# Attention values by pairs of heads in two column strips, and the MLP's normalised half first

**Profiler page.** How to read it: one execution, slowest core, us unless ns; L and a number is a source line. 1 busy time by engine, 2 the same in 40 slices (tenths; PEclk the granted TensorE clock), 3 DMA queues, 4 the chain that set the end, 5 groups by cost and what they waited for, 6 DMA issues and landing times.

```text
span 2483.4 us, 25328 instructions
## 1 busy us (share of the span) xinstructions
PE 2189.6 (88%) x10527; PEld 1654.5 (67%) x10527; DVE 1194.3 (48%) x1490; ACT 811.9 (33%) x998; POOL 241.3 (10%) x200
## 2 busy tenths in 40 slices
PE   1999989899999969999759999997999996799992
PEld 0587765388886547777637766645888844677771
DVE  0293234232322468887556622524223235788883
ACT  1123423010000137777432244211000012577771
POOL 2132010100000020000021301002000000100002
PEclk9999989999999969999979998998999996899996
DMA  7225330211124369999641334011021133799983
GB/s 267 88 88 203 136 145 1 102 52 68 35 102 153 110 233 373 381 381 377 244 168 68 131 122 158 9 68 51 35 102 68 54 125 119 277 378 386 381 338 144
DMA packets 113877, 417.13 MB, mean 168 GB/s; under 512 B 7768, under 2 KB 9928, under 8 KB 89056
## 3 DMA queue, kind: packets, MB, share of 16 engines
q1 hardware_dynamic: 89056, 329.27, 35.7%
q0 software_dynamic: 19920, 68.31, 7.4%
q10 hardware_dynamic: 4784, 17.87, 1.8%
HBM read 378.89 MB, written 36.54 MB: 167 GB/s over the span
## 4 chain that ended last, share of the span: by engine, by line
PE 71%; DVE 16%; ACT 6%; issue 3%; DMA 3%; SPq 0%; ACTq 0%; PEldq 0%; POOL 0%; DVEq 0%; POOLq 0%
PE ps L645 60%; DVE expert_low L1827 7%; ACT expert_high L1364 2%; PE ps L760 2%; PE ps L656 2%; PE ps L773 2%; DVE x_low L1833 2%; DMA ring_lo<-in_w_mod_dram 1%; ACT branch L1397 1%; ACT x_high L1369 1%; DVE work L1852 1%; DVE hidden_low L1839 1%; DVE work L1595 1%; PE ps L911 1%; PE ps L761 1%
## 5 line engine op out<-in xcount | busy, mean ns | idle before, releaser
L1827 DVE TENSOR_TENSOR expert_low<-ring_lo,expert_high 128x2048 fp32r<-128x2048 f32 x192 | 432.9, 2285 | 26.9 <-ACT expert_high L1364 26.9
L1364 ACT ACTIVATE expert_high<-ring_lo 128x2048 fp32r<-128x2048 f32 x192 | 367.3, 1915 | 158.7 <-PE ps L645 133.1
L645 PE MATMUL ps<-ring_lo,hT 128*128 128x512 f32 (+1 forms) x800 | 314.5, 552 | 12.5 <-ACT hT L1198 12.3
L645 PEld LDWEIGHTS ps<-ring_lo,hT 128*128 128x128 f32 x800 | 150.9, 191 | 164.1 <-issue 160.4
L645 PE MATMUL ps<-expert_high,x_high 128*128 128x512 f32 x512 | 207.5, 405 | 9.6 <-DVE expert_low L1827 9.6
L645 PE MATMUL ps<-branch,ring_lo 128*128 128x320 f32 x768 | 214.4, 432 | 0.0
L645 PE MATMUL ps<-expert_high,x_low 128*128 128x512 f32 x512 | 201.9, 394 | 0.0
L645 PE MATMUL ps<-expert_low,x_high 128*128 128x512 f32 x512 | 200.9, 392 | 0.0
L1313 ACT ACTIVATE work<-ps 128x640 f32<-128x640 f32 x48 | 33.7, 703 | 501.7 <-PE ps L645 501.7
L645 PE MATMUL ps<-h_hi,w_hi 128*128 128x320 f32 x768 | 186.2, 324 | 1.7 <-issue 1.7
L645 PEld LDWEIGHTS ps<-branch,ring_lo 128*128 128x128 f32 x768 | 143.6, 190 | 53.3
(11 more groups left out here) (272 smaller groups left out, 3195.6 us busy)
## 6 DMA issues: line engine op xcount, KB each, us to landing
ring_lo<-in_w_gate_dram SPq DMA_DIRECT2D x64, 1024.0 KB, 8.4
ring_lo<-in_w_up_dram SPq DMA_DIRECT2D x64, 1024.0 KB, 7.1
ring_lo<-in_w_down_dram SPq DMA_DIRECT2D x64, 1024.0 KB, 7.5
ring_lo<-in_w_in_dram SPq DMA_DIRECT2D x26, 2048.0 KB, 7.9
ring_lo<-in_w_mod_dram SPq DMA_DIRECT2D x24, 2048.0 KB, 13.0
y_dram<-branch ACTq DMA_DIRECT2D x32, 512.0 KB, 8.9
ring_lo<-in_w_out_dram SPq DMA_DIRECT2D x4, 2048.0 KB, 8.9
work<-mod_dram POOLq DMA_DIRECT2D x12, 512.0 KB, 9.0
```

What stands on the lines that cost most here:

```text
L645: return pe.matmul(out, lhsT, rhs, start=(k == 0), stop=(k == n - 1))
L1364: A(e_high[n % HIGH], e_raw[n % RAW], ACT.Copy).then_inc(ec_a.sem, 1)
L1827: TT(out=e_low[n % RAW], in0=e_raw[n % RAW], in1=e_high[n % HIGH].bitcast(F32), op=ALU.subtract).then_inc(el_v.sem, 1)
```

**Timings so far.**

| What | Time |
|---|---|
| Three timed runs | 2484.94 us median |
| The profiled execution | 2485.23 us, its span 2483.4 us |
| Busy over the span: TensorE / VectorE / ScalarE / GpSimd | 88% / 48% / 33% / 10% |
| Stretch 214 to 341 us (attention, first layer) | TensorE busy 123.85 of 127.00 us, granted clock 0.96 |
| In it, GpSimd's two additions to hT (128x2560) | 5.587 us each, the second from 219.03 us |
| In it, a 512-column record of a score matmul (62 of them) | 0.641 us mean |
| Stretch 341 to 424 us (retention) | TensorE busy 77.18 of 83.00 us, granted clock 0.95 |
| Stretch 424 to 486 us (MLP products) | TensorE busy 61.60 of 62.00 us, granted clock 1.00; the last product ends at 485.60 us |
| Stretch 486 to 510 us (norm, spatial products, turns) | TensorE busy 9.65, VectorE 20.05, GpSimd 12.42 of 24.00 us, granted clock 0.72 |
| The same stretches of the second layer | begin at 1417.5, 1546, 1628 and 1690 us, the last ends at 1714 us |

**Reference program.**

```python
k_all = jnp.concatenate([ka, k_ctx.astype(ka.dtype)], axis=1)
v_all = jnp.concatenate([va, v_ctx.astype(va.dtype)], axis=1)
att = block_attention(qa, k_all, v_all)          # softmax(q k^T / sqrt(d)) v
...
def chunk_mlp(u, v, w_s, b_s, g_norm):
    B, S, _ = u.shape
    vn = rms_norm(v, g_norm).reshape(B, S // BLOCK, BLOCK, N_MLP_GROUPS, MLP_GC)
    f = jnp.einsum('gij,bnjgc->bnigc', w_s, vn) + b_s.T[None, None, :, :, None]
    return u * f.reshape(B, S, MLP_W).astype(u.dtype)

cm = chunk_mlp(jax.nn.gelu(mu), jax.nn.gelu(mv), lw['w_spatial'], lw['b_spatial'], lw['mlp_norm'])
mix = (jax.nn.sigmoid(g_att) * jnp.einsum('bsc,cd->bsd', att, lw['w_att_o'])
       + jax.nn.sigmoid(g_ret) * jnp.einsum('bsc,cd->bsd', ret, lw['w_ret_o'])
       + jax.nn.sigmoid(g_mlp) * jnp.einsum('bsc,cd->bsd', cm, lw['w_mlp_o']))
```

**Modification.** In attention, scores run two units ahead. VectorE divides the exponentials by their sum before they are turned. Values are made for two heads at once, head i in output partitions 0 to 63 and head i+4 in partitions 64 to 127, with V as the stationary operand and the turned probabilities moving; the result is already channel by token, so the turn of the attention output is gone, and the output weights are loaded in the matching order of rows. The two modulation groups inside attention start at units 14 and 26. In the MLP the v half comes first, and its norm, spatial products, gating and turns are interleaved with the products of u; GpSimd's subtraction for the low part goes tile by tile, and the first three splits of gate weights lie among the gatings.

```diff
-                 ("gr", 0), ("mu", 1), ("mv", 3),
+                 ("gr", 0), ("mv", 1), ("mu", 3),
```

TensorE, attention:

```diff
                 def turn_probs(u):
-                    w(pe, e_a, l, u + 1)
+                    w(pe, nm_v, l, u + 1)
                     if u >= 1:
                         w(pe, pt_a, l, u)
...
+                def values(v):
+                    tt = v // 4
+                    w(pe, pt_a, l, 2 * v + 2)
+                    if v >= 2:
+                        w(pe, at_a, l, v - 1)
...
                     for c in range(nk):
...
-                        i = mm(ps[:, 6 + tt % 2, h * DH:(h + 1) * DH], probT[u % 2][:, c * P:(c + 1) * P], v, c, nk)
-                    i.then_inc(pv_p.sem, 1)
-
-                def turn_att(tt):
...
+                        for a in range(2):
...
+                            i = mm(ps[a * DH:(a + 1) * DH, 6 + v % 2, 0:P], val, probT[a][:, c * P:(c + 1) * P], c, nk)
+                            if c == nk - 1:
+                                i.then_inc(pv_p.sem, 1)
...
                 for u in range(NU):
-                    if u + 1 < NU:
-                        score(u + 1)
...
+                    if u + 2 < NU:
+                        score(u + 2)
+                    if u >= 2 and u % 2 == 0:
+                        values(u // 2 - 1)
                     turn_probs(u)
-                    if u >= 1:
-                        values(u - 1)
-                    if u >= 11 and (u - 11) % HQ == 0:
-                        turn_att((u - 11) // HQ)
```

TensorE, MLP:

```diff
+                mlp_product(0, "mv", 0)
+                turn_ret(NT - 1)
+                for tt in range(1, NT):
+                    mlp_product(0, "mv", tt)
...
                 for tt in range(NT):
...
+                    mlp_product(1, "mu", tt)
+                    spatial(tt)
                     if tt >= 1:
                         turn_cm(tt - 1)
-                turn_cm(NT - 1)
...
+                        if n == 0:
+                            turn_cm(NT - 1)
```

ScalarE, attention:

```diff
                 for u in range(NU):
...
+                    take_probs(u)
+                    if u + 2 < NU:
+                        exp_unit(u + 2)
...
+                        take_att((u - 3) // 2)
```

VectorE, attention:

```diff
+                def norm_probs(u):
+                    n = 640 if u // HQ < NS else P
+                    w(V, e_a, l, u + 1)
+                    step.do(V.reciprocal(recip[:, u:u + 1], psums[:, u:u + 1]))
+                    TS(out=prob[u % 2][:, 0:n], in0=prob[u % 2][:, 0:n], scalar1=recip[:, u:u + 1], scalar2=None,
+                       op0=ALU.mult).then_inc(nm_v.sem, 1)
...
+                row_max(0)
+                row_max(1)
+                norm_probs(0)
+                for u in range(1, NU):
+                    if u + 1 < NU:
+                        row_max(u + 1)
+                    norm_probs(u)
```

VectorE, MLP:

```diff
-                for n in range(3):
-                    split_gate(n)
...
+                    w(V, m_a, l, NT + tt + 1)
...
+                    if 1 <= tt < NT - 1:
+                        split_gate(tt - 1)
```

GpSimd, MLP:

```diff
-                w(G, m_p, l, 2 * NT)
-                for n in range(2):
-                    part = slice(n * 4 * T, (n + 1) * 4 * T)
-                    G.tensor_tensor(out=h_lo[:, part], in0=hT[:, part], in1=h_hi[:, part].bitcast(F32),
-                                    op=ALU.subtract
+                for tt in range(NT):
+                    w(G, m_p, l, NT + tt + 1)
+                    low, high = (m.rearrange("p (k t) -> p k t", k=KD)[:, :, tok(tt)] for m in (h_lo, h_hi))
+                    G.tensor_tensor(out=low, in0=h3[:, :, tok(tt)], in1=high.bitcast(F32), op=ALU.subtract
```

More of the change, by code:

```diff
@@ L48 @@
 QK_TURNS = ((0,), (1, 2), (3,), (4, 5))
-MOD_TURNS = {2: 1, 4: 2}
+MOD_TURNS = {14: 1, 26: 2}
 DEST, N_OVER, E_OVER = NTAB, NTAB + 2 * NT, NTAB + 2 * NT + 1
@@ L256, in planned @@
         def planned(key, s):
-            use_of[key], slot_of[key] = uses[s], s
-            uses[s] += 1
+            n = 2 if key[1] == "o0" else 1
+            use_of[key], slot_of[key] = uses[s] + n - 1, s
+            uses[s] += n
             plan.append(key)
@@ L311, in trunk @@
         pt_p = signal("probs_turned", 40)
+        nm_v = signal("probs_normed", 40)
         pt_a = signal("probsT_ready", 40)
         pv_p = signal("pv_done", 40)
-        at_v = signal("att_ready", NT)
-        at_p = signal("att_turned", NT)
-        at_a = signal("attT_ready", NT)
+        at_a = signal("attT_ready", 20)
         kd_g = signal("kdec_ready", 8)
@@ L341, in trunk @@
         hh_v = signal("h_high_parts", 1)
-        hl_g = signal("h_low_parts", 2)
+        hl_g = signal("h_low_parts", NT)
         wg_v = signal("gate_split", 24)
@@ L432, in last_read @@
             z = {"q": (z_p, 2 * NT - 1), "kv": (z_p, 2 * NT), "qr": (z_p, 3 * NT), "kr": (z_p, 4 * NT),
-                 "vr": (z_p, 5 * NT), "gr": (gr_p, NT), "mu": (m_p, NT), "mv": (m_p, 2 * NT),
+                 "vr": (z_p, 5 * NT), "gr": (gr_p, NT), "mv": (m_p, NT), "mu": (m_p, 2 * NT),
                  "out0": (w_p, 2 * NT - 1), "out1": (w_p, 2 * NT)}
@@ L457, in source @@
                 l, name = key
-                if name[0] == "o" and name[1] != "u":
-                    return rows(I[("w_att_o", "w_ret_o", "w_mlp_o")[int(name[1])]][l]), 4, D
+                if name in ("o1", "o2"):
+                    return rows(I["w_ret_o" if name == "o1" else "w_mlp_o"][l]), 4, D
                 if name[:3] == "out":
@@ L499, in _ @@
                         sp.wait_ge(*last_read((key[1], guest[s])))
+                    held[s] = key
+                    if key[1] == "o0":
+                        for a in range(2):
+                            part = slice(a * DH, (a + 1) * DH)
+                            sp.dma_start(slot[s][part, :].rearrange("p (i c) -> p i c", i=4),
+                                         I["w_att_o"][key[0], 4 * DH * a:4 * DH * (a + 1), :].rearrange(
+                                             "(i d) c -> d i c", d=DH)).then_inc(full[s], 16)
+                        continue
                     load(s, *source(key))
-                    held[s] = key
                     continue
@@ L537, in trunk @@
         zq = w_(11264, NT * 768).rearrange("p (t c) -> p t c", t=NT)
-        prob = [w_(15104 + 640 * b, 640) for b in range(2)]
+        prob = [w_(15104 + 640 * a, 640) for a in range(2)]
         dec_tmp = w_(15104, 1024).rearrange("p (f h i) -> p f h i", f=2, h=HR)
         rope_tmp = w_(15104, 1024)
-        probT = [w_(16384 + 640 * b, 640) for b in range(2)]
+        probT = [w_(16384 + 640 * a, 640) for a in range(2)]
         qk_tmp = w_(16384, 640)
@@ L748, in _ @@
                     project_split(2, "vr", tt)
+                NU = NT * HQ
                 def score(u):
-                    tt, h = divmod(u, HQ)
-                    half, i4 = divmod(h, 4)
-                    b = 2 * (u % 2)
+                    v, a = divmod(u, 2)
+                    tt, i4 = divmod(v, 4)
+                    b = 2 * a
                     if u >= 2:
                         w(pe, e_a, l, u - 1)
-                    part = slice(half * DH, half * DH + DH)
+                    part = slice(a * DH, a * DH + DH)
                     if tt < NS:
@@ L766, in turn_probs @@
                 def turn_probs(u):
-                    w(pe, e_a, l, u + 1)
+                    w(pe, nm_v, l, u + 1)
                     if u >= 1:
                         w(pe, pt_a, l, u)
-                    nk = 5 if u // HQ < NS else 1
-                    for c in range(nk):
+                    for c in range(5 if u // HQ < NS else 1):
                         out = ps[:, 4, c * P:(c + 1) * P] if c < 4 else ps[:, 5, 0:P]
@@ L774, in turn_probs @@
                     i.then_inc(pt_p.sem, 1)
[L776 to L783, removed]
+                def values(v):
[3 more added lines that the diff above has]
+                        w(pe, at_a, l, v - 1)
+                    if 2 * v in MOD_TURNS:
+                        pe.wait_ge(mod_ev, MODT * l + 4 + 4 * MOD_TURNS[2 * v])
                     nk = 5 if tt < NS else 1
                     for c in range(nk):
[L786 to L791, removed]
-                        i = mm(ps[:, 6 + tt % 2, h * DH:(h + 1) * DH], probT[u % 2][:, c * P:(c + 1) * P], v, c, nk)
-                    i.then_inc(pv_p.sem, 1)
-                def turn_att(tt):
[L796 to L801, removed]
+                        for a in range(2):
+                            kv = 640 + DH * a
+                            if tt == PROMPT:
+                                val = zq[:, PROMPT, kv:kv + DH]
+                            elif c < NS:
+                                val = zq[:, c, kv:kv + DH]
+                            else:
+                                val = v_cache[:, kv - 640:kv - 640 + DH]
+                            i = mm(ps[a * DH:(a + 1) * DH, 6 + v % 2, 0:P], val, probT[a][:, c * P:(c + 1) * P], c, nk)
+                            if c == nk - 1:
```

(121 more changed lines are left out.)

**Effect.** The kernel needs nearly the same time, 0.42% less.

The changed kernel takes 2474.45 us (median of seven runs, 2472.12 to 2475.98), the kernel before 2484.61 us beside it: ratio 0.9958, 95% interval 0.9948 to 0.9967. The profiled execution has a span of 2472.2 us where it was 2483.4.

A forecast was written before the change was run, and what follows sets the result against it. TensorE was taken to bound the kernel in attention and MLP; per layer 15 (units) + 3 (turns) - 7 (normalisation wait) + 14 (MLP) = 25 us, for two layers 50 us: 2435 us, between 2412 and 2462.

The forecast's parts named there:

- The MLP's half: MLP, 24 us before the gates: some 8 us of spatial products and turns and 2 us waiting stay, 14 us saved per layer.
- the slow five-element operation beside GpSimd: MLP before the change: a five-element VectorE operation took 5.41 us beside GpSimd's subtraction, which now goes tile by tile.
- Values for two heads at once, in two strips of output partitions: Attention: strips overlap, a pair takes 1.1 to 1.5 us, a unit 2.55 us instead of 3.03; 15 us saved per layer.
- The feared alternative: Attention: strips run one after the other, normalisation loop sets a 3.6 us unit; about 2501 us, slower given 0.03.
- the five dropped turns of the attention output: End of attention: the five turns of its output go, 3 us saved per layer.
- The normalisation beside GpSimd: Start of attention: the first normalisation probably waits for both GpSimd additions of 5.6 us; 7 us lost per layer.
- the sum: Whole kernel: 15 + 3 - 7 + 14 = 25 us saved per layer, 50 us for two layers, giving 2435 us.
- The failed step: Modulation groups in attention: 64 records in 6.98 us, cited only to show strips overlap; no cost term for them.

The follow-up runs named there:

- the kernel with both edits: The changed kernel with GpSimd's addition done tile by tile and ScalarE emptying the modulation group's bank before its copy and exponential: 2420.43 us, ratio 0.9748.

**Why the prediction was wrong in size.**

The direction was right, the size was not: 50 us were forecast, 10 us came.

**The cause.** The change speeds up attention's units (a unit is one head of one tile) and then stops TensorE at three places per layer: at the start, behind two GpSimd additions, and once behind each of the two modulation groups, which are products of another stage put between the units. After each stop TensorE works at half clock (1.2 GHz), behind a modulation group for about 12 us. With both kinds of stop taken away the kernel takes 2420.4 us, 54 us less than the changed kernel; taken away one at a time they give 19.2 us (additions) and 34.6 us (modulation groups). With the stops left in place but filled with matmuls that nobody reads, the granted clock stayed at 1.00 in these stretches and the kernel took 2439.8 us, 34.7 us less; 28.3 us of that lie in attention. Taking both kinds of stop away shortens attention by 52.4 us in the two layers together, some 22 us of it the waits. So more than half of the loss is the half clock behind the stops, the rest the stops themselves.

**The MLP's half: right.** 14 us per layer were forecast. With the MLP's part alone on the kernel before, the time was 2453.95 us, 30 us less or 15 us per layer. The norm's chain, the slow five-element operation beside GpSimd and the idle TensorE did disappear behind the other half's products.

**Values for two heads at once, in two strips of output partitions: right.** 2.55 us per unit were forecast, 2.59 us came, from 3.03 us; the values of two heads take 1.24 us where they took 2.30 us. The feared alternative, strips one after the other and a loop of 3.6 us, did not happen. Forecast for the units and the five dropped turns of the attention output together were 18 us per layer; with both stops taken away the attention part gives (2453.95 - 2420.43) / 2 = 16.8 us per layer.

**The normalisation beside GpSimd: right mechanism, too small.** 7 us per layer were forecast for the wait alone. The forecast had the first normalisation (VectorE's division of the exponentials by their sum) wait for both additions; each of the first two waited for one, and took 3.77 and 4.95 us instead of 0.55. TensorE idled 4.03 and 2.04 us, 6.1 us in all, and then turned and scored at half clock, for which the sum had nothing. With the addition done tile by tile 9.6 us per layer came back. The Trainium skill, in "SBUF — State Buffer", section "Who interferes with whom", says that VectorE and GpSimd share a pair of SBUF ports under an exclusive lock held for a whole instruction, that a tensor-scalar operation can need it and that a reduction does not on this chip. The trace agrees: the normalisations ended 0.3 to 0.4 us after GpSimd's additions, while a reduction from PSUM between them took 0.81 us.

**The failed step: a term that was left out.** The sum took it for granted that the modulation groups cost what they did, and it had no term for TensorE's clock. The first group stays at unit 14, the second moves from unit 30 to unit 26, and both now write the bank of PSUM that the very next pair of heads writes, while ScalarE empties that bank only behind a copy and an exponential. TensorE waits 2.84 us there, twice per layer, and its next units run at half clock: behind the first group until about 288 us, 12 us after the wait ends. Emptying the bank first gave 17.3 us per layer back, of which 5.7 us are the waits. Before the change a bank took the output of a whole tile, and a group's bank was wanted only after the values of two more heads; no wait on the emptying was recorded, and the clock stayed at 1.00 behind the first group.

With the measured terms the sum is 15 + 16.8 - 9.6 - 17.3 = 4.9 us per layer, 9.8 us in all, and 10.2 us were measured. As each term is a difference between runs, this says no more than that the two losses add up: with both taken away 2420.43 us were measured, where the sum of the two gave 2420.7 us. Of the 40 us that are missing from the forecast, 34.6 us are the modulation groups' stops and 5.2 us what the additions cost beyond 7 us per layer; the units gave 2.4 us less than forecast and the MLP 2 us more.

On the clock the Trainium skill says in "TensorE: Matmul & The Clock Gate", section "What's actually happening", that "the default state is throttled, and activity releases the throttle". The trace agrees: 0.62 and 0.63 granted in the stretches behind the modulation groups' waits, 1.00 in those stretches where matmuls that nobody reads were put into the wait.

**What to carry to other kernels.**

When a loop on a saturated TensorE is made shorter, list every place where it can now stop for a few microseconds, and price each by the wait and by the slow stretch behind it: here a wait of 2.84 us cost 8.4 us (47.5 us from the first modulation group to the second, 39.1 us without the wait). Read the buffers of whatever is interleaved with the loop: who takes that bank next, and what stands ahead of the engine that empties it. Two orders mended it without new buffers: empty first what the next matmul needs, and run a large GpSimd operation in pieces behind the work that frees its input.

**What the runs showed of the hardware that was not expected.**

- Matmuls on constants, put into a wait that stays, took 34.7 us off the kernel, 28.3 us of it in attention: the waits were as long (6.15 and 6.06 us against 6.13 and 6.15 us from scores to the held-up work), and TensorE's granted clock was 1.00 instead of 0.66 and 0.62.
- The half clock outlasted its occasion: behind the first modulation group of the changed kernel TensorE was busy for 11.97 of the 12 us from 276 to 288 us, at a granted clock of 0.50 and 0.51, before the clock rose.
- A wait of 0.94 us at the start of attention was followed by half clock in the first layer of one execution (scores of 2.07 us soon after), and by none in its second layer (scores of 1.12 us) nor in the first layer of the kernel with both edits. In the kernel before, half clock set in at about 1530 us, at the end of the second layer's attention, with no wait recorded just ahead of it (from a unit's values to the next scores it took 2.16 us, and 1.15 us a unit earlier). What told these apart was not tried.
- Two column strips of 64 output partitions overlap almost fully with 32-bit floats: 20 records of 128 columns took 1.24 us. At the rate of an MLP product (16 records of 512 columns in 7.03 us) they would take 2.2 us one after the other, by an estimate from the changed kernel's trace.
